# The second half of x loaded, turned and normalised inside the first SwiGLU block, which takes ten tiles of the first half ahead

**Profiler page.** How to read it: one execution, slowest core, us unless ns; L and a number is a source line. 1 busy time by engine, 2 the same in 40 slices (tenths; PEclk the granted TensorE clock), 3 DMA queues, 4 the chain that set the end, 5 groups by cost and what they waited for, 6 DMA issues and landing times.

```text
span 1439.6 us, 21362 instructions; the slowest of 8 cores (1428.7 to 1439.6 us)
## 1 busy us (share of the span) xinstructions
PE 1301.0 (90%) x7702; PEld 645.0 (45%) x7702; DVE 534.6 (37%) x893; ACT 544.7 (38%) x718; POOL 119.9 (8%) x229
## 2 busy tenths in 40 slices
PE   3799999956676989999999999999799999999996
PEld 2344444422232434444444444455566644444443
DVE  2411121346888631211322321157655453112133
ACT  3611111359887531111332112143688754111122
POOL 2111100001111100000001111110000010000000
PEclk9899999987775999999999999999999999999998
DMA  8999870215889965552246997840200245462002
GB/s 185 169 171 157 142 120 9 37 30 77 126 125 151 167 121 89 101 93 42 45 74 113 167 168 131 139 71 26 60 2 11 50 75 104 82 109 43 1 15 103
DMA packets 41661, 133.13 MB, mean 92 GB/s; under 512 B 7704, under 2 KB 10960, under 8 KB 41432
## 3 DMA queue, kind: packets, MB, share of 16 engines
q0 software_dynamic: 33168, 119.81, 51.0%
q1 hardware_dynamic: 7664, 11.73, 2.5%
q10 hardware_dynamic: 728, 0.23, 0.1%
HBM read 245.22 MB, written 6.32 MB: 175 GB/s over the span
## 4 chain that ended last, share of the span: by engine, by line
PE 80%; DMA 6%; ACT 5%; DVE 4%; issue 3%; POOL 0%; DVEq 0%; SPq 0%; ACTq 0%; POOLq 0%
PE pss L527 41%; PE pss L560 20%; DMA s_unit<-mod_w 4%; PE pss L623 3%; PE pss L738 3%; PE pss L880 2%; PE pss L905 2%; PE pss L836 2%; ACT s_hT L1022 2%; PE pss L672 1%; PE pss L502 1%; DVE s_xn L1351 1%; PE pss L469 1%; DMA s_xtok<-xin 1%; DMA s_unit<-lru_w_in 1%
## 5 line engine op out<-in xcount | busy, mean ns | idle before, releaser
L527 PE MATMUL pss<-s_hT,s_unit 128*128 128x512 bf16 x2816 | 618.2, 381 | 9.7 <-ACT s_sg L1067 4.4
L527 PEld LDWEIGHTS pss<-s_hT,s_unit 128*128 128x128 bf16 x2816 | 274.7, 98 | 341.1 <-issue 18.2
L560 PE MATMUL pss<-s_act,s_unit 128*128 128x512 bf16 x1408 | 313.5, 379 | 0.0
L1417 DVE TENSOR_TENSOR s_act<-s_sg,pss 128x512 bf16<-128x512 f32 x176 | 120.6, 687 | 466.1 <-PE pss L527 440.9
L1067 ACT ACTIVATE s_sg<-pss 128x512 f32<-128x512 f32 x176 | 104.4, 596 | 455.2 <-PE pss L527 454.7
L560 PEld LDWEIGHTS pss<-s_act,s_unit 128*128 128x128 bf16 x1408 | 137.5, 98 | 163.2
L1004 ACT ACTIVATE s_sq<-s_xT 128x512 bf16<-128x512 f32 x104 | 63.7, 627 | 281.9 <-DVE s_xT L1368 273.9
L1368 DVE SCALAR_TENSOR_TENSOR s_xT<-pss,s_coefg,s_xT 128x512 f32<-128x512 f32 x96 | 70.8, 749 | 237.5 <-PE pss L560 212.7
L1204 ACT ACTIVATE s_PT<-pss,s_maskb 128x1024 bf16<-128x1024 f32 x96 | 103.2, 1112 | 27.0 <-PE pss L880 27.0
L1848 POOL DMA_DIRECT2D s_unit<-ffn_w_gu x88 | 46.8, 540 | 517.4 <-PE pss L527 218.9
L623 PE MATMUL pss<-s_hT,s_unit 128*128 128x512 bf16 x256 | 68.8, 435 | 10.4 <-ACT s_hT L1022 7.4
(11 more groups left out here) (159 smaller groups left out, 830.8 us busy)
## 6 DMA issues: line engine op xcount, KB each, us to landing
s_unit<-ffn_w_gu POOLq DMA_DIRECT2D x88, 512.0 KB, 9.4
s_unit<-mod_w POOLq DMA_DIRECT2D x72, 512.0 KB, 12.1
s_unit<-ffn_w_down POOLq DMA_DIRECT2D x32, 704.0 KB, 7.8
s_xtok<-xin SPq DMA_DIRECT2D x8, 512.0 KB, 11.6
s_unit<-lru_w_in POOLq DMA_DIRECT2D x16, 256.0 KB, 6.6
y<-s_ytok SPq DMA_DIRECT2D x8, 512.0 KB, 2.6
s_unit<-att_w_qkv POOLq DMA_DIRECT2D x6, 512.0 KB, 15.6
s_unit<-lru_w_out POOLq DMA_DIRECT2D x4, 512.0 KB, 9.1
```

The source lines that it names most:

```text
L527: mm = PE.matmul(ps[b][:], sv[:, dc, g, :], hT[:, dc, half(tt)], start=(dc == 0), stop=(dc == DC - 1))
L560: mm = PE.matmul(ps[b][:], sv[:, fc, :], act[tt][:, fc, :], start=(fc == 0), stop=(fc == FC - 1))
L1417: DVE.tensor_tensor(out=act[tt][:, j, :], in0=sg[k % 4][:], in1=p[:], op=ALU.mult).then_inc(prod_at[f], 1)
```

**Timings so far.**

| | before |
|---|---|
| time, median of 3 | 1441.56 us |
| profiled execution: its own time / its span | 1440.63 us / 1439.6 us |
| TensorE matmul busy, whole span | 1301.0 us (90%) |
| DMA busy, 0 to 140 us, after the first slice | near 100% in nearly every slice of 3.5 us |
| TensorE busy, 36 to 53 us / granted clock | 7.09 of 17.00 us / 0.76 |
| TensorE busy, 53 to 58 us / granted clock | 4.94 of 5.00 us / 0.50 |
| TensorE busy, 58 to 290 us / granted clock | all of it / 0.98 to 1.00 |
| Silu of one step (ScalarE), mean | 596 ns |
| product of one step (VectorE), mean | 687 ns |
| Ln and Exp of one half's rstd (ScalarE), mean | 680 and 631 ns |

**Computes.**

```python
def rmsnorm(x, g):
    y = x * lax.rsqrt(jnp.mean(x * x, axis=-1, keepdims=True) + EPS)
    return y * g

def modulation(cvec, w, b):
    m = jax.nn.silu(cvec) @ w + b
    return m.reshape(cvec.shape[0], N_SUB, 3, D_MODEL)

def sub_in(x, g, m, sidx):
    shift, scale = m[:, sidx, 0], m[:, sidx, 1]
    return rmsnorm(x, g[sidx]) * (1 + scale[:, None, :]) + shift[:, None, :]

def swiglu(h, w_gu, w_down):
    gt, up = jnp.split(h @ w_gu, 2, axis=-1)
    return (jax.nn.silu(gt) * up) @ w_down

# first block of a layer; D_MODEL 1024, D_FF 2816, 1024 tokens on a core
x = x + 0.5 * sub_gate(m, 0) * swiglu(sub_in(x, g, m, 0), ffn_w_gu[layer, 0], ffn_w_down[layer, 0])
```

**Change tried.** The loads of the last four tiles of x wait until the second gate/up tile has landed; weights begin when the second tile of x has landed. The first four tiles of x are turned and summed before the block, the other four inside it, after steps 3, 4 and 5; their squares are summed after steps 6 and 7, rstd is computed after step 7, and normalising follows at steps 7 to 10. The first block takes ten tiles of the first half ahead (EARLY 10; the other three blocks keep 5). The small computation on the LRU's lambda moves to steps 28 and 30. Buffers are laid out so that the late tiles of x do not lie under what is written early.

```diff
-EARLY = 5
+EARLY = [10, 5, 5, 5]
...
-        steps = [(j, tt) for tt in range(TT) for j in range(EARLY)] + \
-                [(j, tt) for j in range(EARLY, FC) for tt in range(TT)]
+        steps = [[(j, tt) for tt in range(TT) for j in range(e)] + [(j, tt) for j in range(e, FC) for tt in range(TT)]
+                 for e in EARLY]
...
+        def pe_turn_x(tc):
+            for hf in range(2):
+                b, n, freed = banks.take(("xi", tc, hf), freed=(x_lo if hf == 0 else x_hi, tc + 1))
+                if freed:
+                    PE.wait_ge(*freed)
+                if hf == 0:
+                    PE.wait_ge(xtok_in[tc], 16)
+                for q in range(4):
+                    dc = hf * 4 + q
+                    mm = PE.transpose(ps[b][:, q * 128:(q + 1) * 128], xtok[tc][:, dc * 128:(dc + 1) * 128], ident[:])
+                mm.then_inc(full[b], 1)
...
         def pe_ffn(f):
-            left = {0: [[]], 1: [[2, 3, 4, 5], [6, 7]], 2: [[7]], 3: [[6, 7]]}[f]
-            if f == 0:
-                for idx in FIRST_MODS:
-                    pe_mod(idx)
-            for k, (j, tt) in enumerate(steps):
+            left = {0: [[]] * 6 + [[0, 1, 2, 3], [4, 5, 6, 7]], 1: [[2, 3, 4, 5], [6, 7]], 2: [[7]], 3: [[6, 7]]}[f]
+            for k, (j, tt) in enumerate(steps[f]):
...
+                if f == 0:
+                    for tc in {3: [4], 4: [5, 6], 5: [7]}.get(k, []):
+                        pe_turn_x(tc)
                 if k < len(left):
                     for dc in left[k]:
                         pe_sumsq(s, 1, dc)
...
         def act_ffn(f):
+            k0 = 8 if f == 0 else 0
             for k in range(2 * FC):
-                for dc in [range(4), range(4, 6), range(6, 8)][k] if k < 3 else ():
+                for dc in [range(4), range(4, 6), range(6, 8)][k - k0] if k0 <= k < k0 + 3 else ():
                     act_apply(s, 1, dc)
                 p, s_full, n = whole(("gu", f, k, 0))
                 ACT.wait_ge(s_full, n)
                 if k >= 4:
                     ACT.wait_ge(prod_at[f], k - 3)
                 ACT.activation(out=sg[k % 4][:], in_=p[:], func=AF.Silu).then_inc(silu_at[f], 1)
+                if f == 0:
+                    for tc in {3: [4], 4: [5, 6], 5: [7]}.get(k, []):
+                        act_x(tc)
+                    for dc in {5: range(4), 6: range(4, 8)}.get(k, []):
+                        act_sq(0, 1, dc)
+                if k == k0 - 1:
+                    act_rstd(s, 1)
...
         def dve_ffn(f):
-            for dc in range(4):
-                dve_xn(s, 1, dc)
+            k0 = 8 if f == 0 else 0
+            if k0 == 0:
+                for dc in range(4):
+                    dve_xn(s, 1, dc)
...
-                if k < 2:
-                    dve_xn(s, 1, 2 * k + 4)
-                    dve_xn(s, 1, 2 * k + 5)
+                if f == 0:
+                    for tc in {3: [4], 4: [5, 6], 5: [7]}.get(k, []):
+                        dve_x(tc)
+
+                for dc in {k0 - 1: range(4), k0: range(4, 6), k0 + 1: range(6, 8)}.get(k, ()):
+                    dve_xn(s, 1, dc)
...
         def pool_program():
-            POOL.wait_ge(xtok_in[5], 16)
+            POOL.wait_ge(xtok_in[1], 16)
...
         def sp_program():
             for tc in range(8):
+                if tc == 4:
+
+                    i, want = slot_want["gu", 0, 1]
+                    SP.wait_ge(slot_in[i], want)
                 SP.dma_start(out=xtok[tc][:], in_=xin[tc * 128:(tc + 1) * 128, :]).then_inc(xtok_in[tc], 16)
```

More of the change, by code:

```diff
@@ L134, in build_program @@
         const_in = sem("const_in")
+        ident_in = sem("ident_in")
         gw_in = sem("gw_in")
@@ L241, in build_program, with x0, n0 @@
                 with contextlib.ExitStack() as es:
-                    xtok = [sb(f"xtok{i}", [128, D], F32, es) for i in range(8)]
+                    def x0(i):
+                        return sb(f"xtok{i}", [128, D], F32, es)
+                    def n0(i):
+                        return sb(f"xn0_{i}", [128, H], F32, es)
+                    xn0 = [n0(i) for i in range(5)]
+                    xt456 = [x0(4), x0(5), x0(6)]
+                    xt01 = [x0(0), x0(1)]
+                    xn0 += [n0(5)]
+                    xt7 = [x0(7)]
+                    xt23 = [x0(2), x0(3)]
+                    xtok = xt01 + xt23 + xt456 + xt7
                     stg = [sb(f"stg{i}", [128, 128], F32, es) for i in range(3)]
-                    xn0 = [sb(f"xn0_{i}", [128, H], F32, es) for i in range(DC)]
+                    xn0 += [n0(6), n0(7)]
                 with contextlib.ExitStack() as es:
@@ L339, in build_program @@
                 ro += n
-        N_CONST = 2 + sum(len(specs) for specs in stg_specs)
+        N_CONST = 1 + sum(len(specs) for specs in stg_specs)
         def cview(nm, n):
@@ L376, in lend @@
                 until[i], holder[i] = last_use, key
-        steps = [(j, tt) for tt in range(TT) for j in range(EARLY)] + \
-                [(j, tt) for j in range(EARLY, FC) for tt in range(TT)]
-        last_step = {j: k for k, (j, _) in enumerate(steps)}
+        steps = [[(j, tt) for tt in range(TT) for j in range(e)] + [(j, tt) for j in range(e, FC) for tt in range(TT)]
+                 for e in EARLY]
+        last_step = [{j: k for k, (j, _) in enumerate(st)} for st in steps]
         MOD_FFN = {0: (8, 11, 1), 2: (48, 22, 2)}
@@ L392, in mods_after @@
             each = 2 if n > 11 else 1
-            i = (k - 2 * EARLY - 1) // 3
-            at = k > 2 * EARLY and (k - 2 * EARLY - 1) % 3 == 0 and i < 11
+            k0 = EARLY[f] if f == 0 else 2 * EARLY[f] + 1
+            i = (k - k0) // 3
+            at = k >= k0 and (k - k0) % 3 == 0 and i < 11
             return [m0 + each * i + e for e in range(each)] if at else []
@@ L408, in plan_ffn @@
         def plan_ffn(f, st):
[L409 to L413, removed]
+            for k, (j, tt) in enumerate(steps[f]):
+                if tt == 0:
+                    plan(("gu", f, j), (st, 0, last_step[f][j]))
+                elif j >= EARLY[f]:
+                    for m in mods_after(f, k - 1):
+                        plan(("mod", m), (st, 0, k - 1))
+                if j < EARLY[f] or tt == 1:
                     for m in mods_after(f, k):
@@ L529, in pe_ffn @@
                     mm.then_inc(full[b], 1)
-                if k == last_step[j]:
+                if k == last_step[f][j]:
                     slot_done[key] = [(full[b], n)]
+                if f == 0:
+                    for tc in {3: [4], 4: [5, 6], 5: [7]}.get(k, []):
+                        pe_turn_x(tc)
                 if k < len(left):
@@ L956, in pe_program @@
         def pe_program():
+            banks.skip.update((6, 7))
+            PE.wait_ge(ident_in, 16)
+            for tc in range(4):
+                pe_turn_x(tc)
             for i, n_ in enumerate(stg_n):
                 b, n, freed = banks.take(("stg", i), freed=(cpack_at, i + 1))
+                if freed:
+                    PE.wait_ge(*freed)
                 if i == 0:
@@ L961, in pe_program @@
                 PE.transpose(ps[b][:, 0:n_], stg[i][0:n_, :], ident[0:n_, 0:n_]).then_inc(full[b], 1)
[L962 to L977, removed]
+            for dc in range(DC):
+                pe_sumsq(0, 0, dc)
+            for idx in FIRST_MODS:
+                pe_mod(idx)
             pe_ffn(0)
@@ L991, in whole, with act_x @@
             return ps[b], full[b], n + 1
+        def act_x(tc):
+            p, s_full, n = whole(("xi", tc, 0))
+            ACT.wait_ge(s_full, n)
+            ACT.activation(out=xT[:, 0:4, tc * 128:(tc + 1) * 128],
+                           in_=p[:].rearrange("p (q c) -> p q c", q=4), func=AF.Copy).then_inc(x_lo, 1)
         def act_sq(s, tt, dc):
@@ L1067, in act_ffn @@
                 ACT.activation(out=sg[k % 4][:], in_=p[:], func=AF.Silu).then_inc(silu_at[f], 1)
+                if f == 0:
[5 more added lines that the diff above has]
+                    act_rstd(s, 1)
+                if f == 0 and k == 28:
+                    ACT.activation(out=t1[:], in_=lam_sb, func=AF.Abs).then_inc(lam_a, 1)
+                    ACT.wait_ge(lam_a, 1)
+                    ACT.activation(out=t1[:], in_=t1[:], func=AF.Exp, scale=-1.0).then_inc(lam_a, 1)
                 if f == 2 and k == 38:
@@ L1248, in act_program @@
         def act_program():
-            ACT.dma_start(out=ident[:], in_=identin).then_inc(const_in, 16)
+            ACT.dma_start(out=ident[:], in_=identin).then_inc(ident_in, 16)
             ACT.dma_start(out=link_sb[:], in_=linkin).then_inc(const_in, 16)
@@ L1255, in act_program @@
                     ro += n_
+            for tc in range(4):
+                act_x(tc)
+            for dc in range(DC):
+                act_sq(0, 0, dc)
             ACT.wait_ge(cpack_at, 3)
[L1257 to L1269, removed]
+            ACT.activation(out=tmpc[:], in_=cv_sb, func=AF.Silu).then_inc(cond_silu, 1)
             act_rstd(0, 0)
```

(34 more changed lines are left out.)

**Effect.** Change in run time: +0.67%.

The changed kernel took 1448.91 us (median) against 1440.39 us before: the ratio is 1.0067, 95% interval 1.0047 to 1.0088. It is slower by 0.7%, clear of noise and inside 2%. Each median is of four executions, one of which on either side was in a slower state of the chip and is left out of the ratio (1448.86 against 1439.23 us). The profiled execution took 1448.97 us, its span is 1447.9 us (core 4; spans of all cores 1437.2 to 1447.9).

| | after |
|---|---|
| TensorE matmul busy, whole span | 1303.3 us (90%) |
| first matmul of the first step | 42.10 us (before, on its slowest core: 53.06 us) |
| first down product of the first block (its 44 steps are done) | 219.58 us (before: 212.09 us) |
| TensorE busy, 80 to 95 us / granted clock | 6.61 of 15.00 us / 0.84 |

What follows compares the result with a forecast made beforehand. Loads bound the kernel until the first step, then TensorE is full. From 1440 us, -8.5 + 6 + 1.7 + 1.5 + 8.5 + 1 = +10, rounded down to 1449 us, range 1437 to 1460.

Steps and rivals of the forecast that it cites:

- sums of squares: On TensorE's path in the first block: eight sums at 216 ns of a warm matmul, a loss of 1.7 us.
- The new wait: TensorE before step 10: a 15.3 us chain on ScalarE and VectorE against 6.9 us of steps, about 8.5 us lost.
- The gain at the front: Before the first step: four tiles of x leave the front, so it starts 7 to 9 us earlier, taken as 8.5.
- The moved work: Between steps: 32 of 64 turns, half of 9.4 us busy plus 5.4 idle, a loss of about 6 us.
- The late x: In the DMA: late x shares it with gate/up tiles 2 and 3, each needed one step later, 1.5 us lost.
- The lower clock: On TensorE: the idle stretch may lower the clock, as after the idle lead-in (0.50), about 1 us lost.
- The two rival ends: Whole kernel: about 1475 us if late x stalls several gate/up tiles (slower, 0.04); 1440 or just under without step 10's wait.

**Why the prediction was right.**

**What happened.** The change made the kernel 0.7% slower (medians 1440.39 and 1448.91 us, ratio 1.0067), and the main cause is a new wait of TensorE in the first SwiGLU block. The first product of the second half of tokens needs all eight pieces of that half's normalised input. The change computes them only after step 7 of the block, and TensorE then has two steps, 6.9 us, to do while ScalarE and VectorE need 15.4 us. TensorE stood for 8.67 us and came back at a lower clock, so that the next step took 6.11 instead of 3.62 us. With twelve instead of ten tiles of the first half ahead, and nothing else changed, the wait was 1.76 us and the kernel 1440.91 us, as fast as before. With all eight pieces normalised ahead of the next Silu and product, and ten tiles as in the change, the wait was 3.70 us and the kernel 1444.85 us. With both, the wait was gone and the kernel took 1438.48 us.

Which core is the slowest changes from profile to profile, so starts are best compared on the mean of the eight cores (us):

| kernel | first step | first step of the second half | first down product | third SwiGLU block | median time |
|---|---|---|---|---|---|
| before | 50.40 | | 209.13 | 751.10 | 1440.39 |
| changed | 41.38 | 93.74 | 217.94 | 758.70 | 1448.91 |
| twelve tiles ahead | 42.14 | 94.35 | 209.25 | 750.19 | 1440.91 |
| pieces in one go | 41.70 | 89.25 | 212.87 | 754.29 | 1444.85 |
| both | 41.75 | | 207.46 | 748.36 | 1438.48 |
| all of x issued at once | 47.49 | 98.01 | 222.14 | 764.63 | 1453.34 |

**The prediction's sum, term by term.** It forecast 1449 us. The terms below run up to the block's first down product; the first column of measurements compares the slowest core of each profile, the second the mean of the eight cores.

| term | forecast | slowest cores | mean of cores |
|---|---|---|---|
| first step earlier | -8.5 | -11.0 (53.06 to 42.10 us) | -9.0 |
| turns of the second half, now between steps | +6 | about +3.5 (four tiles of 0.87 to 0.90 us) | +3.5 |
| sums of squares | +1.7 | +1.7 (0.86 + 0.88) | +1.7 |
| waits for the late x | +1.5 | +2.4 (1.58 + 0.85) | +1.4 |
| wait before the second half | +8.5 | +8.7 | +8.7 |
| lower clock | +1 | +2.5 at the step behind the wait, about -0.8 at the first steps | +2.4 and about -0.5 |
| sum | +10 | +7.0 (lag seen: 7.5) | +8.2 (lag seen: 8.8) |

- *The new wait* was the step that decided the sign, and it was read from the rows of before alone: the two lists in program order, with the durations of rstd, of an application, a norm, a Silu and a product, against the steps left. The forecast chain was 15.3 us and the measured one 15.4 us. Both levers on the wait were tried: cover (two more tiles took 6.9 us off the wait) and order (one go instead of four, two and two took 5.0 us off). Two links of the chain are table loads, of 1.28 us each. The Trainium skill, page "ScalarE activation tables: per-element evaluation and per-set limits", section "What a function is on this engine", states that functions of different sets are one load of 1283 ns apart; the trace agrees, with 1283 ns. The page "ScalarE: Activation LUTs" of the Trainium skill, section "What ACT_TABLE_LOAD costs", adds a drain and gives about 2.66 us for a switch. Here the switch to Silu shows only the load: the application ahead of it ends at 86.74 us and the Silu starts at 88.05 us.
- *The gain at the front* was forecast as half of the time that x takes, 8.5 us. On the mean of the cores it was 9.0 us; the 11.0 us of the slowest cores is partly the choice of cores, as in the profile of before the first step began between 48.3 and 53.1 us. With x issued at once but all else as in the change, the first step came 6.1 us later: that much of the lead belongs to the late loads. The other 2.9 us go with the rest of the change, most likely with the earlier release of the weights (after two tiles of x instead of six); that edit was not run by itself, so it is an inference.
- *The moved work* was charged too much. The forecast counted half of the turns' busy and idle time of before. But the idle time, 5.4 us, stood in the first half of the turns alone, and it was a wait for VectorE, which began to copy the turned x out of PSUM only at 27.33 us, after the small operations on the LRU's lambda. The second 32 turns of before ran in 3.69 us with no idle time. Between steps the same 32 turns took 0.87 to 0.90 us a tile, 3.5 us. First TensorE, then VectorE, in the kernel before:

```profile
18.23 4.60 PE L972 MATMUL pss<-s_ident,s_xtok 128*128 128x128 f32 x28
28.17 1.08 PE L972 MATMUL pss<-s_ident,s_xtok 128*128 128x128 f32 x4 [5.35 <-DVE s_xT L1812]
...
32.77 3.69 PE L972 MATMUL pss<-s_ident,s_xtok 128*128 128x128 f32 x32
```

```profile
27.23 0.17 DVE L1808 TENSOR_SCALAR s_Lc<-s_Lc 128x16 f32<-128x16 f32 x1
27.33 2.72 DVE L1812 COPY s_xT<-pss 128x512 f32<-128x512 f32 x4
```

- *The late x* was forecast to hold up two gate/up tiles, 1.5 us. The size was about right, the wait was another: TensorE never waited for a gate/up tile between the first step and the wait; the turns themselves waited for the late x, 1.58 and 0.85 us.
- *The lower clock* was forecast from the lead-in of before, where it stood at 0.50. The step behind the wait ran at 0.58 (95.3 to 101.3 us) and took 2.5 us more than a warm one. At the first steps both kernels pay: before, twelve steps took 44.3 us where warm ones take 41.5 us, so 2.8 us; after, the 37.4 us from the first step to the end of the sums are eight warm steps (27.7 us), sums, turns and waits (7.7 us) and about 2 us.
- *The two rival ends* did not come. The prediction named 1475 us in case the late x held up several gate/up tiles; there was no such wait. And with the wait taken out the kernel was at 1438 to 1441 us, as the prediction said ("1440 or just under").

That the forecast total was almost exact is partly chance. On the mean of the cores the turns cost 2.5 us less than forecast and the clock about 1 us more, and the lag of 8.8 us at the first down product is 7.6 us at the third block; and core to core the spans of one execution differ by 11 us.

**What stays open.** What the earlier release of the weights brings by itself was not tried, nor what it is worth that VectorE's work on lambda left the front. On the slowest cores the LRU block behind the first SwiGLU block seems to move by some 3 us between the kernel with twelve tiles ahead and the one with both edits (756.29 and 752.77 us at the third block, from 209.56 and 209.49 us). On the mean of the eight cores the distance is 1.8 us at either point, so this is mainly a matter of which core is looked at. Of the lag or lead to the kernel before, 0.5 to 1.2 us changes between the first down product and the third block in these kernels, and one profile of each does not say why.

**What to carry to other kernels.**

Work that is moved from an idle front into a busy loop costs TensorE its busy time there (here 0.87 to 0.90 us for each tile that is turned), not the idle time that stood around it before. What must be counted besides is the chain on the other engines behind it, up to the point where the loop needs its result, against the steps that stand between. Write down both in-order lists from the last input of the chain to the first consumer, add durations, and set the look-ahead from that sum: here 15.4 us needs five steps of 3.45 us, and two were given; with four and the pieces in one go no wait was left. Also put the pieces that the critical engine waits for ahead of work for which nothing waits (here the Silu and product of the next step).

**What the runs showed of the hardware that was not expected.**

In these runs TensorE came back at a lower clock from the longer gaps, but not on every core. Stretches right behind the wait, in the kernel with twelve tiles ahead (a gap of 1.76 us), then with the pieces normalised in one go (3.70 us), then the changed kernel (8.67 us); the clock is the third number from the end of each row:

```profile
94.70:98.20 3.50, 3.50 (x20) 1.61 (x21) 1.29 (x2) 1.38 (x3) 0.00 (x0) 1.00 0.02 5
```

```profile
89.65:94.90 5.25, 5.25 (x21) 2.11 (x22) 1.28 (x2) 2.83 (x4) 0.00 (x0) 0.67 0.00 0
```

```profile
95.30:101.30 6.00, 6.00 (x20) 2.17 (x20) 0.00 (x0) 0.60 (x1) 0.00 (x0) 0.58 0.00 0
```

These are the slowest cores: the step behind the shortest gap took 3.61 us, the others 5.30 and 6.11 us, so the wait of 3.70 us cost 1.7 us more than itself and the one of 8.67 us 2.5 us more. All eight cores of each profile had the same gap to within 0.02 us. Behind 1.76 us all eight ran a warm step. Behind 8.67 us all eight lost 1.7 to 2.8 us. Behind 3.7 us six lost 1.7 to 2.8 us and two lost nothing; why those two differ is not shown. One of the two:

```profile
78.38 7.07 PE L553 MATMUL pss<-s_hT,s_unit 128*128 128x512 bf16 x32
89.12 3.61 PE L553 MATMUL pss<-s_hT,s_unit 128*128 128x512 bf16 x16 [3.68 <-ACT s_hT L1051]
```

At the upper level (2.4 GHz; granted clock 1.00 from 101.8 to 112 us) 48 matmuls of 512 columns took 10.38 us, 216 ns each; at the start of the changed kernel's first step, at the lower level (0.50 from 42.0 to 43.7 us), weight loads, one for each matmul, followed each other every 0.43 us (42.48, 42.90, 43.33 us). The Trainium skill, page "TensorE: Matmul & The Clock Gate", section "Wait — 56ns, not 53.3ns?", gives 215.7 ns warm (upper level) and 426.7 ns cold (lower level) from start to start; the trace agrees with both.

The last of the four late tiles of x landed 23 us after its issue, beside the queue of weights, while in the kernel before the chain waited 13.9 us for six tiles, ahead of the weights.
